# Index scores in one float32 matmul over 64 rows instead of two over 128 stacked rows

## The diff under test

The doubled and transposed keys are copied as they are, in float32, to `ikT`, and the queries to `iqT` in rows 0 to 63. The three VectorE splits (four subtractions) go; ScalarE frees the three banks. Each score is one float32 matmul over rows 0 to 63.

```diff
-USES = [(("ik", 0), "V"), (("ik", 1), "V"), (("iq",), "V"), (("ckv", 0), "A"), (("ckv", 1), "A"),
+USES = [(("ik", 0), "A"), (("ik", 1), "A"), (("iq",), "A"), (("ckv", 0), "A"), (("ckv", 1), "A"),
...
-        ikhi = at("ikhi", [P, SEQ], F32R, UT)
-        iklo = at("iklo", [P, SEQ], F32R, UT + 4 * K)
-        iqst = at("iqst", [P, IH * P], F32R, UT + 8 * K)
+        ikT = at("ikT", [P, SEQ], F32, UT)
+        iqT = at("iqT", [P, IH * P], F32, UT + 8 * K)
...
-            part_high(("ik", 0), *natural(ikhi, ("ik", 0), 0))
-            part_high(("ik", 1), *natural(ikhi, ("ik", 1), 1))
+            for n in range(2):
+                act.wait_ge(s_tr, USE_AT[("ik", n)] + 1)
+                for dst, src in natural(ikT, ("ik", n), n):
+                    ins = a.activation(dst, src, ACT.Copy)
+                ins.then_inc(s_fa, 1)
             evac("ZA", 0)
-            part_high(("iq",), (iqst[0:HD, :], tbank(("iq",), slice(0, HD))))
+            bank_copy(("iq",), iqT[0:HD, :], tbank(("iq",), slice(0, HD)))
...
                 if n == 0:
-                    pe.wait_ge(s_fv, freed(USE_AT[("iq",)])[1])
-                dst, q = psum[:, 2 * (head % 2) + half, :], iqst[:, head * P:(head + 1) * P]
+                    pe.wait_ge(s_fa, freed(USE_AT[("iq",)])[0])
+                dst, q = psum[:, 2 * (head % 2) + half, :], iqT[0:HD, head * P:(head + 1) * P]
                 cols = slice(half * 512, (half + 1) * 512)
-                te.matmul(dst, q, ikhi[:, cols], start=True, stop=False)
-                te.matmul(dst, q, iklo[:, cols], start=False, stop=True).then_inc(s_isc, 1)
+                te.matmul(dst, q, ikT[0:HD, cols], start=True, stop=True).then_inc(s_isc, 1)
...
-            for n in range(2):
-                natural_low(("ik", n), n, ikhi, iklo)
-            part_low(("iq",), (iqst[HD:P, :], tbank(("iq",), slice(0, HD)), iqst[0:HD, :]))
-
```

## What the kernel has to compute

```python
sc_idx = jnp.einsum('bqhd,bsd->bqhs', iqb, ik).astype(jnp.float32)
index_score = jnp.einsum('bqhs,bqh->bqs', jax.nn.relu(sc_idx), iwb.astype(jnp.float32))
index_score = jnp.where(admissible, index_score, -jnp.inf)
_, sel = lax.top_k(index_score, topk)
```

## Where the time went without the edit

| what | before |
|---|---|
| time, median of 3 runs (slowest core) | 258.79 us (258.75 to 259.15) |
| span of the profiled execution, slowest core | 257.2 us (cores: 253.7 to 257.2) |
| PE busy | 206.4 us (80%) |
| DVE busy | 203.5 us (79%) |
| ACT busy | 132.4 us (51%) |
| POOL busy | 130.3 us (51%) |
| chain that ended last | DVE 49%, PE 26%, issue 9%, DMA 6%, ACT 5% |
| largest line of the chain | DVE hits L1270, 15% |

### One profiled run, no edit

One profiled execution on the slowest core, in us unless ns is written; L12 is line 12 of the kernel. 1 busy time (PEld: TensorE's weight loads), 2 busy tenths in 40 slices (PEclk: granted clock), 3 DMA queues, 4 the chain that ended last, 5 costly groups with the idle time before them and its releaser, 6 DMA issues.

```text
span 257.2 us, 3333 instructions; the slowest of 8 cores (253.7 to 257.2 us)
## 1 busy us (share of the span) xinstructions
PE 206.4 (80%) x1122; PEld 178.5 (69%) x1122; DVE 203.5 (79%) x376; ACT 132.4 (51%) x258; POOL 130.3 (51%) x135
## 2 busy tenths in 40 slices
PE   0893579995499989999960299895599999899990
PEld 0793479994388879988840288784499998688770
DVE  0599999745924999999999999999889898664533
ACT  3579308089348646337330041550867788795322
POOL 1069804076866998969994070650336422049200
PEclk9999599999959999999997579999679999999997
DMA  6994076773512640497705022000007721005002
GB/s 139 250 324 147 3 171 203 200 206 114 160 43 72 138 120 0 131 204 204 186 34 163 3 79 84 0 4 0 0 1 128 178 59 45 0 3 163 3 0 82
DMA packets 13552, 25.99 MB, mean 101 GB/s; under 512 B 2016, under 2 KB 3296, under 8 KB 13536
## 3 DMA queue, kind: packets, MB, share of 16 engines
q1 hardware_dynamic: 13536, 25.79, 38.1%
HBM read 25.26 MB, written 0.52 MB: 100 GB/s over the span
## 4 chain that ended last, share of the span: by engine, by line
DVE 49%; PE 26%; issue 9%; DMA 6%; ACT 5%; POOL 2%; SPq 1%; POOLq 0%; DVEq 0%; ACTq 0%
DVE hits L1270 15%; PE psum L804 7%; DVE cand L1294 6%; DVE mag L1291 5%; DVE acc L1293 5%; PE psum L809 4%; PE psum L811 4%; PE psum L810 4%; DVE ulo L1161 4%; PE psum L997 4%; DMA xraw<-xt 4%; DMA wraw<-wrest 3%; DVE flo L1164 2%; POOL wlo L419 2%; DVE score L1252 2%
## 5 line engine op out<-in xcount | busy, mean ns | idle before, releaser
L419 POOL TENSOR_TENSOR wlo<-wraw,whi 128x512 fp32r<-128x512 f32 x56 | 75.8, 1383 | 34.9 <-ACT whi L541 34.7
L809 PE MATMUL psum<-whi,uhi 128*128 128x512 f32 (+1 forms) x128 | 52.0, 406 | 2.7 <-ACT ka L615 2.7
L810 PE MATMUL psum<-wlo,uhi 128*128 128x512 f32 (+1 forms) x128 | 50.6, 395 | 0.0
L811 PE MATMUL psum<-whi,ulo 128*128 128x512 f32 (+1 forms) x128 | 50.5, 394 | 0.0
L541 ACT ACTIVATE whi<-wraw 128x512 fp32r<-128x512 f32 (+1 forms) x64 | 37.5, 619 | 16.0 <-DMA wraw<-wrest 9.4
L1270 DVE TENSOR_SCALAR_CACHE_REDUCE hits<-score,cand 128x1024 uint8<-128x1024 f32 x31 | 39.4, 1271 | 0.0
L809 PEld LDWEIGHTS psum<-whi,uhi 128*128 128x128 f32 x128 | 25.4, 198 | 7.3 <-ACT ka L615 3.1
L811 PEld LDWEIGHTS psum<-whi,ulo 128*128 128x128 f32 x128 | 25.2, 197 | 4.6
L810 PEld LDWEIGHTS psum<-wlo,uhi 128*128 128x128 f32 x128 | 25.4, 198 | 4.0
L809 PE MATMUL psum<-fhi,uhi 128*128 128x256 f32 (+1 forms) x50 | 15.8, 317 | 9.1 <-DVE flo L1164 7.8
L463 POOL TENSOR_TENSOR xacc<-xacc,xsq 128x1024 f32<-128x1024 f32 x6 | 15.4, 2562 | 12.3 <-ACT xsq L583 11.7
(11 more groups left out here) (234 smaller groups left out, 510.5 us busy)
## 6 DMA issues: line engine op xcount, KB each, us to landing
wraw<-wrest SPq DMA_DIRECT2D x56, 256.0 KB, 3.4
xraw<-xt SPq DMA_DIRECT2D x7, 512.0 KB, 8.2
fraw<-wfirst SPq DMA_DIRECT2D x8, 258.0 KB, 5.7
wraw<-wkeys SPq DMA_DIRECT2D x8, 224.0 KB, 8.3
xraw<-xt SPq DMA_DIRECT2D x2, 256.0 KB, 4.9
caus<-caus SPq DMA_DIRECT2D x1, 512.0 KB, 8.8
h<-xrows SPq DMA_DIRECT2D x1, 512.0 KB, 8.2
fgain<-fgain SPq DMA_DIRECT2D x1, 512.0 KB, 5.1
```

Of the source, the lines that this page charges most:

```text
L419: g.tensor_tensor(split_of(c, 1)[:, k, 0:CHUNK_W[c]], raw, hi, ALU.subtract).then_inc(s_wlo, 1)
L809: te.matmul(dst, xh, wh, start=first, stop=False, **kw)
L810: te.matmul(dst, xh, wl, start=False, stop=False, **kw)
L811: return te.matmul(dst, xl, wh, start=False, stop=last, **kw)
```

## On the chip

The edit cost 1.2% of the run time.

| what | before | after |
|---|---|---|
| time, median of 5 runs each | 259.15 us (258.75 to 259.62) | 264.11 us (260.67 to 266.53) |
| ratio on record | | 1.0125, interval 1.0068 to 1.0181 |
| span of the profiled execution, slowest core | 257.2 us | 262.3 us |
| ratio in a later measurement on one chip (9 runs after, 14 before) | | 1.0045, interval 1.0023 to 1.0066 |

Both ratios leave out executions in which TensorE of a pair of cores ran the end of the kernel at a lowered clock and the time rose by over 1.5%; the first ratio still holds one such execution, the profiled one, among three, and the later one none.

The account below looks back on a forecast made before the run. The bound was the chain from TensorE's first score through ScalarE's relu to VectorE's sums and search. Nothing for the removed subtractions, 0.4 us for the later first score and TensorE's 3.2 us absorbed gave 259.2 us, range 258.2 to 260.4.

Parts of the forecast that it names:

- Removing VectorE's splits brings nothing: Before the first score: VectorE's four subtractions end at 79.02, TensorE's first score starts at 79.85, so removing them gains nothing.
- The first score comes 0.4 us later: One float32 matmul takes about 0.87 us against 0.47 for the pair, so relu, first sum, search and end come 0.4 later.
- TensorE's other 3.2 us are absorbed: Behind the scores: TensorE loses 8 x 0.4 = 3.2 us; later waits of 13.2 us (TensorE) and 9.0 us (ScalarE) absorb it.
- The rival: In VectorE's search: shifted TensorE and GpSimd work frees one or two slowed steps, near 257.8 us; chance of faster 0.19.

## Afterwards

### Why the prediction was wrong

**The main cause.** Where no core ends at a lowered clock, the change makes the kernel about 1.2 us slower, because the eight scores hold TensorE 0.91 us each instead of 0.47, and what TensorE does behind them comes about 3 us later: ScalarE's copies and GpSimd's weight splits then meet VectorE's threshold search 2.6 us later in it, at a worse place. With the longer scores kept, but 14 other matmuls behind them left out so that this delay vanished, the kernel took 1.0017 of the time of before (0.9992 to 1.0042), and its search was back at 84.0 us (83.95 before, 85.0 in the changed kernel, means over cores). With the old pairs issued twice, the same delay and no other part of the change, the first split again came 2.3 us later in the search and its first steps cost 0.46 us more; cores at full clock (a mean granted clock of 0.9 or more) lost 0.4 us there (the recorded ratio, 1.0141, holds lowered clocks too). The larger part of the first median of 264.11 us is a granted clock of 0.81 in the tail of cores 0 and 1, worth 7.6 us on core 1 (84.8 us against 77.2). The kernel before also ran a core under a mean clock of 0.9 to over 260.5 us, in 27 of 54 later executions, but with a mean of 0.80 to 0.84 in all but one of them, where the changed kernel has 0.86 to 0.88; what makes its cores fall at 150 us and stay there is open.

**Removing VectorE's splits brings nothing:** held. VectorE was idle there in both kernels, waiting for the relu (2.23 us before, 7.86 us in the changed kernel). A kernel with one short rounded matmul and no splits was no faster than before either (1.0029, 1.0001 to 1.0057).

**The first score comes 0.4 us later:** held. The estimate of 0.87 us for a 512-column float32 matmul was 0.91; the relu started 0.49 us later behind the first score, and the search 0.34 us later (16.34 us behind it instead of 16.00). The Trainium skill's page "FP8 and Floating Point Precision", section "TensorE Precision Notes", says that true float32 takes 4 passes through the array; the trace agrees, with 0.91 us against about 0.23 for one rounded matmul.

**TensorE's other 3.2 us are absorbed,** so that only the first score's lateness counts: this is the step that failed. It was read from two waits, 13.2 us of TensorE and 9.0 us of ScalarE, and both did absorb it: they shrank to 11.2 and 7.4 us. But the pace there is VectorE's, and GpSimd's work slows VectorE's small operations where they overlap. GpSimd came later because it waits for ScalarE, which waits for the gate unit. The first steps of the search (five in the changed kernel, the same stretch four before) cost 7.62 us over the undisturbed 1.84 each, instead of 6.88. It is the place and not the lateness alone: with the float32 scores over all 128 rows, GpSimd's splits came about 1.5 us later in the search than before, and the same steps cost 6.6 us on three cores at full clock and 8.0 on the fourth. One step of the changed kernel, from VectorE's timeline on core 1, shows the price:

```profile
107.21 1.27 DVE L1267 TENSOR_SCALAR_CACHE_REDUCE hits<-score,cand 128x1024 uint8<-128x1024 f32 x1
...
108.52 1.27 DVE L1290 SCALAR_TENSOR_TENSOR acc<-cnt,neg 128x1 int32<-128x1 f32 x1
109.83 1.20 DVE L1291 SCALAR_TENSOR_TENSOR cand<-acc,bit,mag 128x1 int32<-128x1 int32 x1
111.06 1.22 DVE L1288 TENSOR_TENSOR mag<-cand,bit 128x1 int32<-128x1 int32 x1
```

The count over 1024 columns takes its usual 1.27 us; the three operations on one column, 0.16 to 0.22 us each when GpSimd rests, take 1.2 us each, about as long as one of GpSimd's splits (7.53 us for six). The Trainium skill's page "SBUF — State Buffer", section "Who interferes with whom", says that a VectorE instruction with two inputs from SBUF contends with a GpSimd instruction that reads SBUF, and one with at most one such input, outside the two-port modes, does not. The trace agrees: the three operations take two or more tiles each, while the count reads one tile against a threshold of one column and keeps its 1.27 us.

**The rival:** the prediction had the shifted GpSimd work as the way to a faster kernel, with steps running free. One step does run free, but the work it escaped is met by the next steps, and they pay more than was saved. The mechanism was named, its sign was wrong, and it was given a chance instead of a term in the sum: 0.4 plus about 0.8 us on the 258.79 us of before would have made 260.0 us.

**The range,** 258.2 to 260.4 us, misses the first median chiefly by the lowered clock of the tail, which neither the page before nor its view of the cores (0.920 to 0.932 on all eight) showed. Where no core has it, the changed kernel's time is 1.0045 of before, about 260.0 us. That this lies inside the range is luck, as the step that makes the difference had failed.

### What to carry to other kernels

Slack on the engine that is delayed says only that this engine can wait: ask what its later results hold back on other engines, and whether that work disturbs the one that sets the pace. Where GpSimd and a chain of small VectorE operations overlap, a shift of 2 to 3 us is a term of the sum. On eight cores, read the granted clock of every core, and see what the kernel before does in many executions, before a median is laid to the change; a core's mean clock can tell apart two forms of slowness that have the same time.

### What the runs showed of the hardware that was not expected

The lowered clock comes in pairs: cores 0 and 1 of the changed kernel at 0.79 to 0.81 from 152 us to the end, 4 and 5 at 0.81 from about 40 us, between rests, to 190 us, and the other four near 0.93 in the mean, all in one execution. It is 0.81 of 2.4 GHz, neither of the two levels of 1.2 and 2.4 GHz. On core 1 TensorE had rested for 11.2 us before (granted 0.50 between 140 and 146 us), then ran the four microseconds up to 152 us at 0.99 to 1.00 and from there on at 0.81. The Trainium skill's page "TensorE: Matmul & The Clock Gate", Part 1, tells of a limiter at 13/16 (0.8125) of the clock that takes a whole die; the level agrees with the 0.81 here, but in this execution cores 2 and 3 stood near full clock beside 0 and 1, so the measurement says pair, not die. The time depends on where it falls: with it up to 190 us, through VectorE's search, the pair ended at 256.0 and 257.3 us; in the tail at 261.4 and 262.3. What sets it off, and why it lasts to the end in some executions, stays open.

A float32 matmul over 64 rows held TensorE slightly longer than one over 128: the transposes behind the scores started 14.85 us after the first score with 64 rows and 14.16 with 128, 0.09 us a score, and the first relu 1.16 us after it instead of 1.06, on cores at the same clock.
